# Gate columns in the first value weights, and the recurrent head sum behind the vs token tile

### Which function is being tuned?

```python
h = rmsnorm(x, g_mix[l])
(nq, nkc, nvc, nks, nvs, nkw, nvw, ngt, mq, mk, mv, mo, mi, mf) = split_cols(h @ w_in[l], IN_SIZES)
...
o_nsa = nsa_batched(nq, ..., jax.nn.sigmoid(ngt).reshape(B, S, NSA_HEADS, 3), ...)
...
h_m = mlstm_chunkwise(hd4(mq), hd4(mk), hd4(mv), mi + mlstm_b_i[l], mf + mlstm_b_f[l])
mixed = jnp.concatenate([head_rmsnorm(o_nsa, g_head_nsa[l]),
                         jax.nn.sigmoid(mo) * head_rmsnorm(h_m, g_head_mlstm[l])], axis=-1)
x = x + mixed @ w_out[l]
```

### What does the change do?

The 24 gate columns leave their own small input (`gate_w`) and stand beside the `mi`, `mf` columns in the first value weights (264 columns become 288, used for the last two of eight token tiles); ScalarE copies them out, and one transpose replaces the eight gate products of before, one other transpose goes. The two matmuls per decay (high and low rows) become one, with both parts stacked on partitions. The matmuls of `head_sum` move behind those of `vs`. GpSimd takes one square of x and one low part from ScalarE and VectorE; the last weight split of VectorE is made one step earlier. Two blocks of constants that nothing reads are left out, and the warm-up has 22 matmuls in place of 26. The programs of ScalarE and VectorE around `head_sum`, `vs` and `vw` are not touched.

```diff
+W_GATES = W_IF + 3 * NH
+W_WIDE = KT // 2 * W_GATES
...
-                        ins = token_row(ps[:, s, j, 0:W_IF], t, lambda n: tile_of(("mv", n)), W_IF,
+                        used = W_IF if 2 * c + j < PAST else W_GATES
+                        ins = token_row(ps[:, s, j, 0:used], t, lambda n: tile_of(("mv", n)), used, W_GATES,
...
-            for n in range(26):
+            for n in range(22):
...
-            pe.wait_ge(*S.at("small_loaded", 48))
-            for k in range(KT):
-                ins = mm(ps[0:3 * NH, s, 0, 0:NQ], gate_cols[:, k, :], h_last[:, k, QW - NQ:QW], start=k == 0, stop=k == KT - 1)
-            full("gate_rows", ins)
+            read(("mv", "first", TT // 2 - 1))
+            full("gate_rows", nc.tensor.transpose(ps[0:3 * NH, s, 0, 0:P], g_tok[:, 0, :], ident))
...
-            nc.tensor.transpose(ps[:, s, 0, 0:3 * NH], g_rows[:, HALO:NQ], ident[0:3 * NH, 0:3 * NH])
...
-                    for part in range(2):
-                        ins = mm(ps[:, s, j, 0:3 * NQ], row_pick[:, 2 * i + j:2 * i + j + 1].to_broadcast([MH, P]),
-                                 rows_hl[:, part, :], start=part == 0, stop=part == 1)
+                    ins = mm(ps[:, s, j, 0:3 * NQ], row_pick[:, 2 * i + j:2 * i + j + 1].to_broadcast([32 + MH, P]),
+                             rows_hl[:, :], start=True, stop=True)
...
             query_pair("q", 1, own_tokens, NQ, slot=2)
+            token_tile(("vs", 0), slot=3)
             s = open_slot("head_sum", 0)
             pe.wait_ge(*S.next("heads_squared", 3))
             for b in range(2):
                 ins = mm(ps[:, s, b, 0:2 * NQ], ones[:, :], hd[:, 2 * b:2 * b + 2, :].rearrange("p h t -> p (h t)"),
                          start=True, stop=True)
             full("head_sum", ins)
-            token_tile(("vs", 0), slot=3)
             token_tile(("vw", 0), WIN0, slot=0)
...
+            pool.wait_ge(sems["w_high1"], 1)
+            pool.tensor_tensor(split[1][:, 1, 2 * P:KT * P], raw[1][:, 2 * P:KT * P], split[1][:, 0, 2 * P:KT * P].bitcast(FP32),
+                               ALU.subtract).then_inc(sems["w_low1"], 1)
+            pool.wait_ge(sems["x_loaded6"], 16)
+            pool.wait_ge(*S.at("x_summed", 4))
+            pool.tensor_tensor(x_sq[:, :], x_f[:, 6, :], x_f[:, 6, :], ALU.mult).then_inc(*S.up("sixth_squared"))
...
-                    for j in ((3, 4), (5,), (6, 7))[k - 5]:
+                    for j in ((3, 4), (5,), (7,))[k - 5]:
                         square_chunk(j)
...
+                    if t >= PAST:
+                        ins = f(g_tok[:, j, :], ps[:, s, j, W_IF:W_GATES], ACT.Copy, scale=x_col[:, t:t + 1])
...
             for p in range(FT):
                 if p:
                     multiply(p - 1)
+                if p == FT - 1:
+                    ahead(N_W)
...
             multiply(FT - 1)
-            ahead(N_W)
             low_z(FT - 1)
```

More of the change, by code:

```diff
@@ L64 @@
 W_IF = IF_AT + 2 * MH
-W_WIDE = KT // 2 * W_IF
+W_GATES = W_IF + 3 * NH
+W_WIDE = KT // 2 * W_GATES
 W_ORDER = ([("kc", 0), ("vc", 0), ("mv", 0), ("mv", 1), ("mo", 0), ("mo", 1), ("mv", 2), ("mv", 3), ("mo", 2), ("mo", 3)]
@@ L157, in wide @@
         return m[0], m[1]
-    tiles["mv", 0], tiles["mv", 1] = wide(np.concatenate([win[:, C_MV:C_MV + 2 * P], win[:, C_MI:C_MI + 2 * MH]], axis=1))
+    tiles["mv", 0], tiles["mv", 1] = wide(
+        np.concatenate([win[:, C_MV:C_MV + 2 * P], win[:, C_MI:C_MI + 2 * MH], win[:, C_GT:C_GT + 3 * NH]], axis=1))
     tiles["mv", 2], tiles["mv", 3] = wide(win[:, C_MV + 2 * P:C_MV + 4 * P])
@@ L176, in weight_tiles @@
     return stacked
[L179 to L182, removed]
 def parameters(w):
@@ L201, in compression @@
     return (np.ascontiguousarray(np.concatenate(first, axis=1)), np.ascontiguousarray(np.concatenate(second, axis=1)))
-K_ID, K_BLK, K_E0, K_E1, K_CAUSAL = 0, P, 2 * P, 3 * P, 4 * P
+K_ID, K_BLK, K_CAUSAL = 0, P, 2 * P
 K_GROW = K_CAUSAL + 2 * NQ
@@ L219, in constants @@
     c[:, K_BLK:K_BLK + P] = r[:, None] // DH == r[None, :] // DH
-    c[:, K_E0:K_E0 + P] = (r[:, None] % DH == r[None, :])
-    c[:, K_E1:K_E1 + P] = (r[:, None] % DH + DH == r[None, :])
     for j in range(2):
@@ L267, in build @@
 def build(nc, x_rows, mem_rows, w_tiles, params, cmp_first, cmp_second, gate_bias, final_gain, consts, mask_own, mask_halo,
-          pad_rows, gate_w, out):
+          pad_rows, out):
     ctx = ExitStack()
@@ L292, in build @@
         H_BYTES = cursor[0]
-        raw = [keep(f"raw{r}", [P, W_WIDE]) for r in range(RAW)]
-        split = [keep(f"split{s}", [P, 2, W_WIDE], FP32R) for s in range(RING)]
+        wides = [PLACES[W_AT["mv", m]] for m in range(2)]
+        raw = [keep(f"raw{r}", [P, W_WIDE if r in [p[0][0] for p in wides] else KT * P]) for r in range(RAW)]
+        split = [keep(f"split{s}", [P, 2, W_WIDE if s in [p[1][0] for p in wides] else KT * P], FP32R) for s in range(RING)]
         XK_AT = cursor[0]
@@ L312, in build @@
         key_tok = keep("key_tok", [P, TT, MH])
-        rows3 = keep("rows3", [MH, 3, NQ])
-        row_pick = keep("row_pick", [MH, MH], FP32R)
+        row_pick = keep("row_pick", [32 + MH, MH], FP32R)
         shift = keep("shift", [P, NH + 1, 3])
@@ L340, in build @@
         if_tok = at("if_tok", MIX, [P, TT, 2, R_F])
-        g_rows = at("g_rows", MIX + 2048, [3 * NH, NQ])
+        g_rows = at("g_rows", MIX + 2048, [3 * NH, HALO])
         g_turn = at("g_turn", MIX + 2592, [3 * NH, NH, HALO])
         w2 = at("w2", MIX + 2656, [CMP_HID, 2, DH])
-        gate_cols = at("gate_cols", MIX + 3168, [P, KT, 3 * NH])
+        g_tok = at("g_tok", MIX + 3168, [P, 2, 3 * NH])
         hid_bias = at("hid_bias", MIX + 3936, [CMP_HID, 2])
@@ L352, in build @@
         g_i, g_f, g_t, m_rows = [at(n, HM_AT + 4096 * i, [MH, SEQ]) for i, n in enumerate(("g_i", "g_f", "g_t", "m_rows"))]
-        rows_hl = at("rows_hl", HM_AT + 4096, [MH, 2, 3 * NQ], FP32R)
+        rows3 = at("rows3", HM_AT + 4096, [MH, 3, NQ])
+        rows_hl = at("rows_hl", T0 + 39552, [32 + MH, 3 * NQ], FP32R)
         cur = [T0]
@@ L453, in build @@
                  "pv_done out_copied nsa_made nsa_scaled nsa_rooted nsa_normed "
-                 "squared sq_paired sq_added xk_high xk_split xq_made xq_high xh_made rooted xg_made xq_ready xshifted xscaled "
+                 "squared sixth_squared sq_paired sq_added xk_high xk_split xq_made xq_high xh_made rooted xg_made xq_ready xshifted xscaled "
                  "conved gelued z_made z_high z_split "
@@ L587, in query_pair, with token_row @@
                 job_done((kind, 2 * i + 1), job)
-            def token_row(o, t, w, width, between=None):
+            def token_row(o, t, w, width, pitch, between=None):
                 for k in range(KT):
@@ L597, in token_row @@
                         hi, lo = w(1)
-                    ws = slice(k % 4 * width, k % 4 * width + width)
+                    ws = slice(k % 4 * pitch, k % 4 * pitch + width)
                     mm(o, h[:, 0, k, t], hi[:, ws], start=k == 0, stop=False)
@@ L611, in value_tiles @@
                         t = slice((4 * c + j) * P, (4 * c + j) * P + P)
-                        ins = token_row(ps[:, s, j // 2, j % 2 * 2 * P:j % 2 * 2 * P + 2 * P], t, lambda n: w[n], 2 * P)
+                        ins = token_row(ps[:, s, j // 2, j % 2 * 2 * P:j % 2 * 2 * P + 2 * P], t, lambda n: w[n], 2 * P, 2 * P)
                     full(job, ins)
@@ L720, in _ @@
             s = open_slot("gate_rows")
-            pe.wait_ge(*S.at("small_loaded", 48))
-            for k in range(KT):
-                ins = mm(ps[0:3 * NH, s, 0, 0:NQ], gate_cols[:, k, :], h_last[:, k, QW - NQ:QW], start=k == 0, stop=k == KT - 1)
-            full("gate_rows", ins)
+            read(("mv", "first", TT // 2 - 1))
+            full("gate_rows", nc.tensor.transpose(ps[0:3 * NH, s, 0, 0:P], g_tok[:, 0, :], ident))
             s = open_slot("if_rows")
-            read(("mv", "first", TT // 2 - 1))
             for t in range(TT):
@@ L735, in _ @@
             read(("vc", 0))
+            pe.wait_ge(*S.at("small_loaded", 32))
             s = open_slot("hid")
@@ L1157, in _ @@
             load_weights(4)
-            sp.dma_start(gate_cols[:, :, :], gate_w.rearrange("p (k c) -> p k c", k=KT)).then_inc(sems["small_loaded"], 16)
             sp.dma_start(w2[:, :, :], cmp_second.rearrange("h (a d) -> h a d", a=2)).then_inc(sems["small_loaded"], 16)
@@ L1581, in add_chunk @@
             def add_chunk(k):
-                dve.wait_ge(*S.at("x_squared", k + 1))
+                dve.wait_ge(*(S.at("sixth_squared", 1) if k == 6 else S.at("x_squared", min(k + 1, KT - 1))))
                 if k > 1:
@@ L1595, in _ @@
                 if k == 1:
[L1596 to L1599, removed]
+                    dve.wait_ge(sems["w_high0"], 1)
+                    low(split[0][:, 1, 2 * P:KT * P], raw[0][:, 2 * P:KT * P], split[0][:, 0, 2 * P:KT * P]).then_inc(
+                        sems["w_low0"], 1)
                     done[0] = 2
```

(17 more changed lines are left out.)

### What did one profiled run look like?

One profiled execution on the slowest core, in us unless ns is written; L12 is line 12 of the kernel. 1 busy time (PEld: TensorE's weight loads), 2 busy tenths in 40 slices (PEclk: granted clock), 3 DMA queues, 4 the chain that ended last, 5 costly groups with the idle time before them and its releaser, 6 DMA issues.

```text
span 488.0 us, 7994 instructions; the slowest of 8 cores (486.3 to 488.0 us)
## 1 busy us (share of the span) xinstructions
PE 476.0 (98%) x3287; PEld 433.2 (89%) x3287; DVE 311.8 (64%) x576; ACT 209.8 (43%) x346; POOL 29.8 (6%) x29
## 2 busy tenths in 40 slices
PE   8999999999999999999999999999999999999994
PEld 7789999998788899887989877999899999999993
DVE  2873967333777855858976945554415966777774
ACT  4953134145547223436776555222414323232344
POOL 1000000000000000000151330110011000000000
PEclk9997999999999999999999999999999999999998
DMA  7970140146301002371122433999359979999901
GB/s 217 330 242 4 45 140 35 48 130 178 130 34 52 36 1 52 122 256 43 45 87 87 126 133 90 301 337 345 137 144 318 307 260 306 326 320 320 321 13 44
DMA packets 23092, 78.81 MB, mean 161 GB/s; under 512 B 2620, under 2 KB 4220, under 8 KB 22924
## 3 DMA queue, kind: packets, MB, share of 16 engines
q1 hardware_dynamic: 22912, 78.04, 49.9%
q10 hardware_dynamic: 144, 0.26, 0.1%
HBM read 77.76 MB, written 0.52 MB: 160 GB/s over the span
## 4 chain that ended last, share of the span: by engine, by line
PE 85%; DVE 7%; ACT 3%; DMA 2%; issue 1%; SPq 1%; POOL 0%; DVEq 0%; ACTq 0%
PE ps L583 27%; PE ps L556 8%; PE ps L558 8%; PE ps L557 8%; PE ps L599 3%; PE ps L600 3%; PE ps L601 3%; PE ps L906 2%; PE ps L887 2%; PE ps L851 2%; DMA x_f<-in_x_rows 2%; PE ps L1099 2%; PE ps L1101 2%; PE ps L1100 2%; PE ps L739 1%; PE ps L706 1%
## 5 line engine op out<-in xcount | busy, mean ns | idle before, releaser
L583 PEld LDWEIGHTS ps<-xg,raw 128*128 128x128 f32 x832 | 96.0, 190 | 1.5
L583 PE MATMUL ps<-xg,raw 128*128 128x130 f32 x832 | 96.5, 275 | 0.0
L556 PE MATMUL ps<-h,split 128*128 128x512 f32 (+1 forms) x160 | 61.2, 382 | 1.6 <-DVE h L1568 1.4
L1205 ACT ACTIVATE split<-raw 128x1024 fp32r<-128x1024 f32 (+3 forms) x54 | 54.5, 1018 | 19.0 <-DMA raw<-in_w_tiles 12.6
L558 PE MATMUL ps<-h,split 128*128 128x512 f32 (+1 forms) x160 | 60.9, 381 | 0.0
L557 PE MATMUL ps<-h,split 128*128 128x512 f32 (+1 forms) x160 | 60.7, 380 | 0.0
L499 DVE TENSOR_TENSOR split<-raw,split 128x1024 fp32r<-128x1024 f32 (+1 forms) x41 | 49.8, 1222 | 11.6 <-ACT split L1205 11.6
L499 POOL TENSOR_TENSOR split<-raw,split 128x1024 fp32r<-128x1024 f32 x9 | 21.5, 2395 | 269.5 <-ACT split L1205 266.2
L556 PEld LDWEIGHTS ps<-h,split 128*128 128x128 f32 x160 | 30.5, 190 | 8.2 <-DVE h L1568 2.9
L599 PE MATMUL ps<-split,h 128*128 128x264 f32 (+1 forms) x128 | 37.3, 291 | 0.0
L600 PE MATMUL ps<-split,h 128*128 128x264 f32 (+1 forms) x128 | 37.0, 289 | 0.0
(11 more groups left out here) (329 smaller groups left out, 916.3 us busy)
## 6 DMA issues: line engine op xcount, KB each, us to landing
raw<-in_w_tiles SPq DMA_DIRECT2D x128, 512.0 KB, 6.8
x_f<-in_x_rows SPq DMA_DIRECT2D x7, 512.0 KB, 10.8
raw<-in_w_tiles SPq DMA_DIRECT2D x2, 528.0 KB, 15.7
w<-in_cmp_first SPq DMA_DIRECT2D x1, 1024.0 KB, 17.9
mem_f<-in_mem_rows SPq DMA_DIRECT2D x1, 1024.0 KB, 8.2
msk<-in_mask_own SPq DMA_DIRECT2D x1, 880.0 KB, 6.3
raw<-in_w_tiles SPq DMA_DIRECT2D x2, 384.0 KB, 7.9
x_f<-in_x_rows SPq DMA_DIRECT2D x2, 256.0 KB, 5.2
```

The lines of the kernel that those rows point to most:

```text
L556: mm(o, w[0][:, ks], x[0], start=first, stop=False)
L583: ins = mm(ps[:, s, j, 0:n], w[:, k * P:k * P + P], x(k), start=k == ks[0], stop=k == ks[-1])
L1205: copy = lambda o, i: f(o, i, ACT.Copy)
```

### How long did it take before?

| what | value |
|---|---|
| median of 5 runs | 509.6 us (489.38, 489.57, 509.6, 510.29, 510.96) |
| the profiled execution, its own time | 489.8 us |
| its span, slowest core (all cores 486.3 to 488.0) | 488.0 us |
| PE busy | 476.0 us, 98% |
| PEld, DVE, ACT, POOL busy | 433.2, 311.8, 209.8, 29.8 us |
| chain that ended last: PE, DVE, ACT | 85%, 7%, 3% |

### What was expected?

TensorE, busy 98% of the span, was taken to bound the kernel: 489.5 us, less 3 of savings, plus 6.5 of waiting and 1 of lower clock, gave about 494 us, range 489 to 516.

### Faster or slower?

The edit cost 1.8% of the run time.

The changed kernel took 516.39 us as the median of 6 runs (497.85 to 560.09); the kernel before, with five more runs beside it, 500.09 us as the median of 10 (489.31 to 532.96). In a part of the executions of either kernel the cores of a die get a lower clock and the time grows by 3% or more, so the ratio is taken over the executions without that, the traces of the two kernels are read on core 1, whose die had none of it, and the experiments, which all ran under it, are set against the kernel before beside them on the same chip. The ratio is 1.0177, interval 1.0147 to 1.0207. On 489.5 us that is 8.7 us slower.

What follows compares the result with a forecast made beforehand.

Steps and rivals of the forecast that it cites:

- The wait: TensorE ahead of vw: idles 6.5 us for the low part of vw's weights, made behind the moved head sum.
- Nothing behind it takes it back: From the scores on: they start as much later as vw does, and little behind them can recover the 6.5 us.
- The clock: vw behind the new gap: TensorE may be granted 0.50 (1.2 GHz), losing up to 3 us more; 1 us counted.
- the way to 500 us: Gap into scores: lower clock lasts, gate savings hidden by VectorE's row chain; about 500 us; slower by over 2%, chance 0.11.
- The savings: Gate rows, decay matmuls and TensorE's wait ahead of the head sum: together about 3 us less.
- The two terms that were read from rows: TensorE: gate rows become one short transpose, about 1.7 us less; half of eight decay matmuls go, about 0.8 us less.
- the work moved to GpSimd: What GpSimd takes over from ScalarE and VectorE stays off the path; no cost was counted.
- The half microsecond of waiting ahead of the head sum: TensorE's wait of 0.64 us ahead of the head sum mostly goes, about 0.5 us less.
- the last split one step earlier: VectorE's last weight split, made earlier: may give as much as the wider value tiles cost, at most half a microsecond.
- the upper edge: Top of the predicted range, 516 us, set to allow a median from the kernel before's slower group of times.

### Why was the prediction right on the wait and wrong in its sum?

**The main cause.** The changed kernel is 8.7 us slower (ratio 1.0177, interval 1.0147 to 1.0207) because the two products of the recurrent head sum now stand behind the vs tile: vw needs weights that are made behind the head sum, TensorE idles 6.3 us for them, and it then runs at the lower clock. Moving these products alone in the kernel before cost 10.4 us (ratio 1.0201); putting them back alone in the changed kernel brought the ratio to 0.9991.

**The wait: right.** Forecast was that TensorE would idle 6.5 us ahead of vw, for the low part of its weights, which VectorE makes behind the root, the reciprocal and the product of mix. It waited 6.29 us, ended by that low part. The method was to lay the old chain behind the new place of its start. What the forecast didn't name is that vw also takes the PSUM slot of the head sum, which the reciprocal releases; the slot was free at 215.33 on core 1, ahead of the low part at 217.32. One row was misread on the way: VectorE took the vs tile at 211.71, but its last product had begun at 210.62 and vw followed at 210.86 (on core 6 of the kernel before); VectorE was busy with a weight split until then. The 6.5 us don't rest on that.

**Nothing behind it takes it back: right, and more than that.** With vw's weights and slot made free early, and vw waiting 0.7 us, the kernel was still 5.3 us slower than before: the queries hang on mix too, and waits of 1.4 us for their copy and 0.9 us for VectorE's emptying of PSUM stood at the first scores.

**The clock: a term of the sum too small.** One microsecond was counted, up to 3 named. On core 1 TensorE did nothing from 212 to 217 us, was granted 0.50, the level of 1.2 GHz, from 217 to 221, and vw took 10.28 us in place of 7.39. With the gap filled by products that nothing reads, vw at the same distance behind the head sum took 7.53 us at a clock of 1.00, and the ratio was 1.0128: 2.75 us of the loss are the clock on this core, 2.3 us as the median of the eight cores (2.0 to 2.75). The Trainium skill, page "TensorE: Matmul & The Clock Gate", section "What's actually happening", says that the throttled level is the default and that activity releases it; the runs agree, since products without any use kept the clock at 1.00. An estimate by that page, half the clock for all of vw, would double its 7.39 us; the measured growth of 2.9 us on core 1 is less, as the clock was back before vw ended (0.78 granted from 221 to 227 us). For the same reason the way to 500 us that was named, a lower clock that lasts into the scores, did not come about, though its time was nearly met.

**The savings: the step that failed.** About 3 us were to be saved, 2.5 of them outside the head sum's place. The two terms that were read from rows came: the gate rows went from 1.95 us to one transpose of 0.27, and four decay matmuls went, which shortened their two stretches by 1.65 and 0.9 us (medians of the cores). But the work moved to GpSimd was called off the path, and it wasn't: its square of x stretched one sum on VectorE from 1.22 to 2.92 us, and TensorE began the sums of x 0.6 us later; the transposes of their roots came 1.0 us later. With the square back on ScalarE no sum was stretched, and the sums on TensorE began 0.7 us earlier; how much of the kernel's time that is worth isn't shown. A new wait of 0.5 us for the keys of the recurrent part took more; its cause stays open. So 1.0 us was left when the recurrent part began (189.05 against 190.05). The half microsecond of waiting ahead of the head sum, which was to go, became a wait of 1.16 us of vs for its PSUM slot, 0.5 us more than before. And the last split one step earlier gave nothing that shows: the wait it stood ahead of stayed (0.5 us before, 0.6 us after). With the head sum put back, the rest of the change gained 0.4 us, which is less than the spread of the runs.

**The sum.** Forecast was 494 us, 4.5 us above the 489.4 to 489.6 of the kernel before; the executions after that answer to these took 497.85 and 499.06 us, about 4 us more. At the first scores the parts measured in the changed kernel add up: 6.3 us of idling, 2.3 us of clock and 0.5 us more waiting ahead of vs, less 1.0 us of savings, make 8.1 us, and the scores began 8.05 us later (medians of the cores). Against the forecast the clock was 1.3 us short and the savings 2.5 us too generous. The median over all executions, 516.39 us, lies 0.4 us above the upper edge that was given; with 4 us less of loss it would have lain inside.

### What carries over to other kernels?

Before a small product is moved behind a long tile, list all that hangs on its result on the other engines, weight splits and PSUM slots included: whoever reads only the engine that moves sees a wait go, and not the 12 us in which VectorE stands idle for the product. A gap of the matmul engine can cost its length and a slow start behind it, 6.3 us and 2.0 to 2.75 us here. And work handed to an idle engine isn't free while the one it was taken from still runs: look at the durations of the neighbour beside it.

### What did the runs show of the hardware that was not expected?

A sum on VectorE of two SBUF operands took 2.91 to 2.92 us in place of 1.22 beside a square on GpSimd, and ended 1.08 to 1.09 us behind GpSimd's listed end, on the six cores that were read; with the square back on ScalarE every sum took 1.22 us. An operation of VectorE that scales x and subtracts the high part of h, which began 0.23 us ahead of the square, kept its 1.28 us. The Trainium skill, page "GPSIMD Engine Reference", section "Specifications", says that GpSimd shares its SBUF interfaces with VectorE and that instructions of VectorE with two SBUF inputs contend; the stretched sum agrees, with its 1.7 us. Products of 128x128 float32 are two steps of about 0.11 us each on TensorE: 48 of them were 96 steps and took 10.98 us.
